# MoE items: two output buffers, gate ahead of up in the last K tiles, and tile shapes grouped

### Which function is being tuned?

```python
logits = xt @ w_router + b_router
top_v, top_i = lax.top_k(logits, 4)            # 4 of 32 experts
gates = jax.nn.softmax(top_v, axis=-1)
...
h = xb @ w_gu[e] + b_gu[e]                     # 1024 -> 2048, rows of expert e
g, lin = jnp.split(h, 2, axis=-1)
g = jnp.minimum(g, 7.0)
lin = jnp.clip(lin, -7.0, 7.0)
act = g * jax.nn.sigmoid(1.702 * g) * (lin + 1.0)
ys = act @ w_dn[e] + b_dn[e]
...
h = h + sum over the 4 experts of gate * ys
```

### What was edited?

Output rows, places and gates have two buffers each, used by even and odd items, so waits for a scatter are for the one of item i - 2; GpSimd itself waits for the scatter of item i - 1 before it issues that of item i, and there are two empty scatters at the start. In the last two K tiles all gate products come first, then all up products, with semaphores of their own; VectorE multiplies gate by its sigmoid before it takes up. In medium items the order of products is regrouped by piece, in gate and up and in down. The rows' transposes come before the activations' transposes.

```diff
-        ys = QK[:, 1, :, :]
+        ys = [QK[:, 1, :, :], QK[:, 0, :, :]]
...
-            def scatter(i, first=False):
-                pool.wait_ge(S["ys_ready"], i + 2)
-                if not first:
+            def scatter(i, b, first=False):
+                if first:
+                    pool.wait_ge(S["ys_ready"], 1)
+                else:
+                    pool.wait_ge(S["ys_ready"], i + 2)
                     pool.wait_ge(S["cur_ready"], i + 1)
+                if not first or i == -1:
+                    pool.wait_ge(S["scattered_a"], (i + 2) * 16)
+                    pool.wait_ge(S["scattered_b"], (i + 2) * 16)
+                    pool.wait_ge(S["scattered_c"], (i + 2) * 16)
...
-            scatter(-1, first=True)
+            scatter(-2, 0, first=True)
+            scatter(-1, 1, first=True)
...
+            GATE, UP = 0, 1
+            BOTH = (GATE, UP)
+            ORDER = {
+                SMALL: [(0, (k,), BOTH) for k in range(6)] + [(0, (6, 7), (GATE,)), (0, (6, 7), (UP,))],
+                MEDIUM: [(0, (0, 1), BOTH), (1, (0, 1, 2, 3), BOTH), (0, (2, 3, 4, 5), BOTH), (1, (4, 5), BOTH),
+                         (1, (6, 7), (GATE,)), (0, (6, 7), (GATE,)), (0, (6, 7), (UP,)), (1, (6, 7), (UP,))],
+                LARGE: [(c, (k,), BOTH) for k in range(6) for c in range(2)] +
+                       [(c, (6, 7), (part,)) for part in BOTH for c in range(2)],
+            }
...
-                pieces = [(part, c) for part in range(2) for c in parts]
-                for k in range(KD):
-                    pe.wait_ge(arrived[k], (i + 1) * 16)
-                    for n, (part, c) in enumerate(pieces):
...
+                for c, ks, of in ORDER[kind]:
+                    for k in ks:
+                        if k not in seen:
+                            seen.add(k)
+                            pe.wait_ge(arrived[k], (i + 1) * 16)
+                        for part in of:
+                            last = product(kind, 2 * c + part, c, xTm[:, k, :],
+                                           lambda lo, m: gate_up(k, part, lo, m), k == 0, k == KD - 1)
+                            if k == KD - 1 and part == UP:
+                                last.then_inc(S["up_done"], 2 if kind == SMALL else 1)
+                            elif k == KD - 1 and (kind != MEDIUM or c == 0):
+                                last.then_inc(S["gate_done"], 1 if kind == LARGE else 2)
+                            left[k] -= 1
+                        if left[k] == 0 and k < KD - 1:
+                            last.then_inc(S["chunk_used"], 1)
...
+                transpose_rows(i + 2)
                 transpose_activations(0)
-                transpose_rows(i + 2)
...
+                DOWN = {
+                    SMALL: [(0, range(8))],
+                    MEDIUM: [(0, range(4)), (1, range(6)), (0, range(4, 8)), (1, (6, 7))],
+                    LARGE: [(c, (f,)) for f in range(8) for c in range(2)],
+                }
...
-                dve.wait_ge(S["ys_ready"], i + 1)
                 dve.wait_ge(S["scattered_a"], (i + 1) * 16)
                 dve.wait_ge(S["scattered_b"], (i + 1) * 16)
                 dve.wait_ge(S["scattered_c"], (i + 1) * 16)
-                take_places(i)
+                take_places(i, b)
...
                 for c in range(2):
-                    dve.wait_ge(S["gu_done"], i * 3 + (c + 1))
+                    dve.wait_ge(S["gate_done"], i * 2 + (c + 1))
                     ts(gbuf[:, c, :], bank(2 * c), LIMIT, None, ALU.min).then_inc(S["g_ready"], 1)
                 for c in range(2):
...
+                    dve.wait_ge(S["sig_ready"], i * 2 + (c + 1))
+                    tt(gbuf[:, c, :], gbuf[:, c, :], sbuf[:, c, :], ALU.mult).then_inc(S["gs_ready"], 1)
+                for c in range(2):
+                    dve.wait_ge(S["up_done"], i * 2 + (c + 1))
                     ts(ubuf[:, c, :], bank(2 * c + 1), LIMIT, -LIMIT, ALU.min, ALU.max).then_inc(S["u_ready"], 1)
                     dve.wait_ge(S["u_ready"], i * 2 + (c + 1))
-                    stt(ubuf[:, c, :], ubuf[:, c, :], 1.0, gbuf[:, c, :], ALU.add, ALU.mult).then_inc(S["a_ready"], 1)
...
+                    dve.wait_ge(S["gs_ready"], i * 2 + (c + 1))
+                    stt(ubuf[:, c, :], ubuf[:, c, :], 1.0, gbuf[:, c, :], ALU.add, ALU.mult)\
+                        .then_inc(S["act_ready"], 1)
```

More of the change, by code:

```diff
@@ L136, in build @@
         ovm = sb("ovm", [P, 16])
-        base = sb("base", [P, 48])
+        base = sb("base", [P, 49])
         itemf = sb("itemf", [P, 48])
-        item_e = sb("item_e", [1, 48], i32)
-        kind_i = sb("kind_i", [1, 48], i32)
+        item_e = sb("item_e", [1, 49], i32)
+        kind_i = sb("kind_i", [1, 49], i32)
         nov_i = sb("nov_i", [1, 1], i32)
@@ L147, in build @@
         lcur = scr[:, 2068:2070]
-        gcur = scr[:, 2088:2090].rearrange("p (a b) -> p a b", b=1)
+        gcur = [scr[:, at:at + 2].rearrange("p (a b) -> p a b", b=1) for at in (2088, 2096)]
         gidx = scr[:, 2090:2091].bitcast(u32)
-        scur = scr[:, 2092:2095].bitcast(u32)
+        scur = [scr[:, at:at + 3].bitcast(u32) for at in (2092, 2098)]
         at_most_half = scr[0:1, 2110:2110 + E]
-        ahead = scr[:, 2100:2102]
+        ahead = scr[:, 2102:2104]
         pnat = VV[:, 0, 2:4, :].rearrange("p a n -> p (a n)").rearrange("p (j d) -> p j d", j=NT)
@@ L227, in build @@
             sel_ready idxmm_done gidx_ready list_ready dup_done ocur_ready xtrans_done xt_ready esel_ready offs_ready
-            gu_done g_ready u_ready a_ready act_ready sig_ready atrans_done at_ready
+            gate_done up_done g_ready gs_ready u_ready act_ready sig_ready atrans_done at_ready
             ys_ready cur_ready xg_clear h_stored gathered scattered_a scattered_b scattered_c dup_ready chunk_used
@@ L335, in _ @@
             sp.wait_ge(S["chunk_used"], (nov + E) * NCHUNK)
-            sp.wait_ge(S["scattered_a"], (nov + (E + 1)) * 16)
-            sp.wait_ge(S["scattered_b"], (nov + (E + 1)) * 16)
-            sp.wait_ge(S["scattered_c"], (nov + (E + 1)) * 16)
+            sp.wait_ge(S["scattered_a"], (nov + (E + 2)) * 16)
+            sp.wait_ge(S["scattered_b"], (nov + (E + 2)) * 16)
+            sp.wait_ge(S["scattered_c"], (nov + (E + 2)) * 16)
             for j in range(NT):
@@ L417, in gather @@
                                         bounds_check=bound, oob_is_err=False).then_inc(S["gathered"], 16)
-            def scatter(i, first=False):
-                pool.wait_ge(S["ys_ready"], i + 2)
-                if not first:
-                    pool.wait_ge(S["cur_ready"], i + 1)
+            def scatter(i, b, first=False):
[3 more added lines that the diff above has]
+                    pool.wait_ge(S["ys_ready"], i + 2)
+                    pool.wait_ge(S["cur_ready"], i + 1)
+                if not first or i == -1:
+                    pool.wait_ge(S["scattered_a"], (i + 2) * 16)
+                    pool.wait_ge(S["scattered_b"], (i + 2) * 16)
+                    pool.wait_ge(S["scattered_c"], (i + 2) * 16)
+                rows = h[:, 0:1, :].rearrange("p a (c n) -> p (a c) n", c=2) if first else ys[b]
                 pool.reg_alu(bound, bound, 2 * SEQ - 1, ALU.max)
@@ L425, in scatter @@
                 for c, done in enumerate(("scattered_a", "scattered_b")):
-                    pool.indirect_dma_start(sums, bass.IndirectOffsetOnAxis(scur[:, c:c + 1], 0), ys[:, c, :],
+                    pool.indirect_dma_start(sums, bass.IndirectOffsetOnAxis(scur[b][:, c:c + 1], 0), rows[:, c, :],
                                             None, bounds_check=bound, oob_is_err=False, compute_op=ALU.add)\
@@ L429, in scatter @@
                 pool.reg_alu(bound, bound, 4 * SEQ - 1, ALU.max)
-                pool.indirect_dma_start(sums_q, bass.IndirectOffsetOnAxis(scur[:, 2:3], 0), ys[:, 1, 0:D // 4],
+                pool.indirect_dma_start(sums_q, bass.IndirectOffsetOnAxis(scur[b][:, 2:3], 0), rows[:, 1, 0:D // 4],
                                         None, bounds_check=bound, oob_is_err=False, compute_op=ALU.add)\
@@ L438, in _, with item @@
             pool.wait_ge(S["h_stored"], 16)
-            scatter(-1, first=True)
-            def item(i):
+            scatter(-2, 0, first=True)
+            scatter(-1, 1, first=True)
+            def item(i, b):
                 gather(i + 2)
-                scatter(i)
-            with pool.Fori(0, E) as i:
-                item(i)
+                scatter(i, b)
+            with pool.Fori(0, E // 2) as m:
+                item(m * 2, 0)
+                item(m * 2 + 1, 1)
             nov = pool.value_load(nov_i[0:1, 0:1], min_val=0, max_val=EXTRA)
-            with pool.Fori(0, EXTRA) as j:
-                with pool.If(j < nov):
-                    item(j + E)
+            with pool.Fori(0, (EXTRA + 1) // 2) as m:
+                for b in range(2):
+                    with pool.If(m * 2 + b < nov):
+                        item(m * 2 + (E + b), b)
```

(89 more changed lines are left out.)

### What did one profiled run look like?

The page is one execution under the profiler, slowest core; times in us unless marked ns, Lnnn a source line. Parts: engine busy times, 40 slices in busy tenths (PEclk is TensorE's granted clock), DMA queues, the critical chain, the costliest instruction groups (busy, mean ns, idle before and its releaser), DMA issues.

```text
span 1641.2 us, 23173 instructions
## 1 busy us (share of the span) xinstructions
PE 1486.7 (91%) x8575; PEld 574.6 (35%) x8576; DVE 419.4 (26%) x1024; ACT 253.2 (15%) x416; POOL 231.6 (14%) x219
## 2 busy tenths in 40 slices
PE   6999999979899889988989988889889998988867
PEld 3455544433223223233232332332332232323333
DVE  2022534441212222132222222322222122122323
ACT  2112323201111111111011111111111111111111
POOL 1000102211111111111121021111211111111110
PEclk9999999979999999999999999999999999989989
DMA  9300311448988989889898899898998889898720
GB/s 323 111 1 12 120 52 43 158 159 292 385 300 310 397 316 380 301 333 392 335 376 321 302 386 398 328 393 333 378 405 323 304 298 383 313 363 319 300 74 39
DMA packets 106354, 453.51 MB, mean 276 GB/s; under 512 B 21568, under 2 KB 23500, under 8 KB 73464
## 3 DMA queue, kind: packets, MB, share of 16 engines
q1 hardware_dynamic: 84816, 431.94, 68.0%
q0 software_dynamic: 19008, 16.86, 4.6%
q10 hardware_dynamic: 2504, 4.36, 0.7%
HBM read 447.29 MB, written 27.92 MB: 290 GB/s over the span
## 4 chain that ended last, share of the span: by engine, by line
PE 60%; DMA 11%; DVE 6%; issue 5%; POOL 1%; ACT 1%; POOLq 0%; DVEq 0%; ACTq 0%; SPq 0%
PE PS L632 54%; DMA sums<-QK,scr 10%; PE PS L850 3%; PE PS L935 2%; DVE XT L1312 1%; DVE XT L1309 1%; POOL sums L426 1%; DVE XT L1307 1%; PE PS L639 1%; DVE XT L1301 1%; ACT QK L597 1%; DMA scr<-token_rows,scr 0%; DMA h<-sums 0%; DVE scr L1278 0%; POOL rstd L385 0%
## 5 line engine op out<-in xcount | busy, mean ns | idle before, releaser
L632 PE MATMUL PS<-ring,VV 128*32 128x256 f32 (+1 forms) x4096 | 634.3, 500 | 0.0
L632 PE MATMUL PS<-ring,XT 128*32 128x256 f32 (+2 forms) x2496 | 516.8, 523 | 0.0
L632 PEld LDWEIGHTS PS<-ring,VV 128*32 128x32 f32 (+1 forms) x4096 | 162.1, 122 | 436.1 <-issue 430.9
L632 PEld LDWEIGHTS PS<-ring,XT 128*32 128x32 f32 (+2 forms) x2496 | 174.3, 137 | 303.9 <-issue 295.0
L426 POOL DMA_INDIRECT sums<-QK,scr x66 | 103.5, 1568 | 982.1 <-ACT QK L597 934.6
L586 ACT ACTIVATE XT<-XT 128x512 f32<-128x512 f32 x64 | 39.3, 630 | 640.6 <-DVE XT L1301 640.6
L935 PE MATMUL PS<-ident,XT 128*128 128x128 f32 x160 | 33.8, 336 | 99.3 <-DVE XT L1312 99.3
L1268 DVE TENSOR_SCALAR scr<-PS 128x1 uint32<-128x1 f32 x33 | 5.2, 158 | 418.0 <-PE PS L632 418.0
L1301 DVE TENSOR_SCALAR XT<-PS 128x512 f32<-128x512 f32 x64 | 41.2, 686 | 174.5 <-PE PS L632 174.5
L1278 DVE COPY scr<-PS 128x2 f32<-128x2 f32 x32 | 5.1, 159 | 290.1 <-DMA sums<-QK,scr 290.0
L596 ACT ACTIVATE QK<-PS,scr 128x512 f32<-128x512 f32 x32 | 22.0, 687 | 289.0 <-PE PS L632 289.0
(11 more groups left out here) (177 smaller groups left out, 876.0 us busy)
## 6 DMA issues: line engine op xcount, KB each, us to landing
ring<-in_w_gu SPq DMA_DIRECT2D x256, 1024.0 KB, 8.7
ring<-in_w_dn SPq DMA_DIRECT2D x128, 1024.0 KB, 7.1
ring<-in_w_in SPq DMA_DIRECT2D x5, 2048.0 KB, 16.5
ring<-in_w_out SPq DMA_DIRECT2D x2, 2048.0 KB, 14.5
ring<-in_w_ple_gate SPq DMA_DIRECT2D x1, 4096.0 KB, 13.9
h<-in_x SPq DMA_DIRECT2D x4, 512.0 KB, 5.0
token_rows<-XS ACTq DMA_DIRECT2D x4, 512.0 KB, 5.7
sums<-h ACTq DMA_DIRECT2D x1, 2048.0 KB, 19.3
```

The lines of the kernel that those rows point to most:

```text
L632: return pe.matmul(dst, lhsT, rhs, start=start, stop=stop, skip_group_check=shared)
```

### How long did it take before?

| | before |
|---|---|
| median of 3 runs | 1643.75 us (1640.61 to 1645.88) |
| span of the profiled execution | 1641.2 us |
| PE busy | 1486.7 us (91%) |
| DVE busy | 419.4 us (26%) |
| ACT busy | 253.2 us (15%) |
| POOL busy | 231.6 us (14%) |
| HBM read, written | 447.29 MB, 27.92 MB |
| chain that ended last | PE 60%, DMA 11% (of it 10% `sums<-QK,scr`), DVE 6%, issue 5% |

### What was predicted before the run?

Small items were to become bound by weight arrivals, medium ones to stay bound by TensorE. Waits (69 us) and shapes (77 us) remove 146 us of TensorE's path, of which 100 us were taken: 1543 us, range 1515 to 1580.

### Did it help?

The edit saved 2.8% of the run time.

The changed kernel takes 1596.78 us (1593.4 to 1602.55), beside 1644.68 us for the kernel before in the same comparison: a ratio of 0.9722, 95% interval 0.9698 to 0.9747, so 48 us or 2.8% faster. The forecast was 1543 us, 1515 to 1580. The direction was right and the time lies outside the range; a little less than half of the forecast gain came.

A forecast was written before the change was run, and what follows sets the result against it.

The forecast's parts named there:

- Fewer shape changes: Gate and up of 16 medium items: about five of some 32 changes stay, 3.8 us saved, plus about 1 in down: 77 us.
- The further 1 us expected in the down products: Down part of each medium item: fewer tile shape changes save about 1 us, counted within the 77 us.
- the wait for the scatter: Start of activations' transposes: two buffers remove 99.3 us of waiting for VectorE; less 30 for ScalarE's copy, 69 us won.
- The wait for the copy: Activation transposes directly before the down products: about 1 us per item of new waiting for ScalarE's copy, 30 us.
- The limit by the weights: Expert loop: DMA doesn't allow all 146 us off TensorE's path; 100 us taken, small items becoming bound by weight arrivals.
- the forecast's two bounds: The 1140 us stretch at the fullest stretch's DMA levels: 1059 us by share or 1017 by rate, 81 to 123 less.
- The way to be slower: Weights already set the pace, removed waits return as chunk waits, exposed copy adds 1 us per item: 1675 us; slower 0.02.

### Why was the prediction wrong in size?

The experts are done one after another as items: 16 small ones (up to 64 tokens, one tile shape on TensorE) and 16 medium ones (65 to 96 tokens, two tile shapes). The main cause of the measured 48 us is the grouping of tile shapes in the medium items: with only that undone the kernel took 1665.55 us instead of 1596.78, 69 us more. The rest of the change cost 21 us on balance. In small items TensorE only changed what it waits for, and the new place of the rows' transposes made that wait dearer.

Added one after another, the parts are these. The gate products ahead of the up products in the last two K tiles (gate first) and the two buffers, alone, brought 1645.6 to 1626.7 us, 19 won. Putting the rows' transposes ahead of the activations' transposes brought that to 1665.6, 39 lost. Grouping then brought 1596.8, 69 won. Taken the other way round the sizes hold: the order of the transposes cost 37 us in the grouped kernel, and grouping won 67 us with the old order.

In a small item of the kernel before, GpSimd's gather of the next item's rows and the two groups with which TensorE resumed after its wait are these:

```profile
945.99 1.07 POOL L416 DMA_INDIRECT scr<-token_rows,scr  x1 [0.30 <-issue]
```

```profile
959.51 1.11 PE L935 MATMUL PS<-ident,XT 128*128 128x128 f32 x4 [5.29 <-DVE XT L1312]
960.42 1.91 PE L850 MATMUL PS<-ident,scr 128*128 128x128 f32 x8
```

Step by step:

- Fewer shape changes were forecast to give 77 us, 4.8 in each medium item, and gave 69. The mechanism was right and the size nearly so: the eight K tiles of a medium item went from 25.4 to 21.7 us, as forecast. The further 1 us expected in the down products is not seen; a medium item as a whole went from 43.6 to 39.8 us.
- The step that failed is the one by which the wait for the scatter, asked one item older with two buffers, "is gone": 99.3 us of waiting for VectorE, less 30 for ScalarE's copy of the transposed activations, were to give 69 us. The wait for VectorE did go (1.2 us left), but a second one ended almost with it and wasn't looked for, the one for the gathered rows of the next item. In the small item of the lines above, GpSimd issued the gather behind the three DMAs of the scatter, and it landed 13.0 us later, at 959.0. TensorE resumed at 959.51 after 5.3 us of waiting and transposed the gathered rows from 960.42. With the rows' transposes first, as in the change, only half a microsecond of the 5.3 could be won without moving the gather; with the old order about 1.4 us, an estimate from 960.42 - 959.0. Gate first and the two buffers with the old order won 19 us in all, 1.2 for each of 16 small items. In the changed kernel 66.1 us of waiting for rows stand in place of the wait for VectorE, and its small items take 32.8 us on average, 0.9 more than before. With the gather issued ahead of the scatter the kernel took 1517.52 us, 79 less, and the wait for rows was gone; 18.5 us of waiting for VectorE came back.
- The two buffers' slack is worth nothing while the gather stands behind the scatter: with the waits for the last scatter put back, the kernel took 1591.83 us, against 1596.78. Whether it is worth something once the gather goes first wasn't tried.
- The wait for the copy was sized well (35.9 us against 30), but not what goes with the new order. With the rows' transposes first, the activations' transposes (1.06 us) and the copy (0.78 us) come behind the late gather, and TensorE does nothing while it waits. In the small item looked at, its granted clock was at 0.50 for 10.2 us, and the down products took 9.59 us; in one of the kernel before these were 6.8 and 8.1 us. With only that order undone the kernel took 1559.89 us, 37 less. Its waits for the rows, the activations and the copy came to 80.6 us instead of 103.2, 23 less, and the down products of small items took 8.2 us on average instead of 8.9, another 11 for 16 items.
- The limit by the weights was the bound for which the forecast took only 100 of its 146 us. It didn't bind: TensorE's waits show none for a weight chunk, and the changed kernel ran the experts at a DMA share of 0.94. A share of 0.98 and 382 GB/s were reached only with the gather first, at 1517.5 us. That is near the lower of the forecast's two bounds, by rate (123 us less, 1521 us), and well under the one by share (81 us less, 1563 us).
- The way to be slower, weights that already set the pace, didn't come about for the same reason: in small items the ring was even full for a moment (share 0.08 at 978 us).

### What carries over to other kernels?

Before a removed wait is counted as a gain, take everything else that the engine needs at that point (here the gathered rows, needed 0.9 us later in its order and landed 0.5 us before it resumed) and write down when each arrives; the second to arrive is the new limit. In GpSimd's stream of indirect DMAs, the one that somebody waits for goes ahead of those that nobody waits for. And work without a late operand goes ahead of work that has one, the more so where idle time lowers TensorE's clock for what follows.

### What did the runs show of the hardware?

- Changing the tile shape on TensorE cost about 0.14 us each time: 25.1 against 21.7 us for the same matmuls, with 29 changes in eight K tiles against 5. The Trainium skill, "TensorEngine Tiling (Array Packing)", section "Key Properties", says that changing the tiling mode drains the engine. The rows agree in that each change has a price; what it consists of they don't show.
- A gather from GpSimd landed 12.2 to 14.2 us after issue behind a scatter's three DMAs and 7.5 to 8.8 us with none of them ahead, in 15 small items each. In the item looked at of either kernel the DMA share was 1.03 until it landed.
- An idle stretch of 5 us cost more than itself. TensorE stood idle from 965.5, the clock was at its half level from 969.0, and it was back at 979.2, 8.7 us after TensorE had resumed. With two stretches of about 2 us and a transpose between them it fell 0.4 us after TensorE had resumed and was back 3.8 us after. With waits of 1.2 and 0.8 us alone it still fell in some items, in the one looked at for 3.4 us.
